# Taking the softmax exponentials of three attention kinds one step earlier in ScalarE's order

### Which function is being tuned?

```python
def first_block(...):                      # per layer
    proj = rms_norm(x, g) @ w_in
    o_sb  = stick_breaking_attention(...)  # 6 heads, no softmax
    o_mb  = moba_attention(...)            # 6 heads; at 256 tokens a causal softmax
    o_mem = memory_attention(...)          # 4 heads, softmax over 256 memory tokens
    x = x + concat([o_sb, o_mb, o_mem] * silu(gates)) @ w_out

def second_block(...):
    o_swa  = windowed_gqa_sink_attention(...)   # 16 heads, window, meta tokens and a sink
    o_diff = differential_attention(...)        # 8 heads
    # p = softmax(q k * scale + bias); a = p[0] - lam * p[1]; o = a @ v; then a norm per head
    h = h + norm((g_swa * (o_swa @ w_a) + g_diff * (o_diff @ w_b)) @ w_out)
    h = h + norm((silu(gate) * up) @ w_ffn_out)
```

### What was edited?

The tables of places lose the entry "soft" for the kinds mb, mem and diff. At "scores" ScalarE now computes the exponentials of these kinds, where before it did only the stick-breaking work there; "swa" keeps its place "soft". Nothing else differs: the same instructions run, with the same waits.

```diff
 SLOTS = {
...
-    "mb": dict(turn_qk=(2.5,), gate=(2.25, 4.25), scores=(3, 3), soft=(3.5, 3.5), turn_p=(4.5, 5), out=(5.5, 7),
+    "mb": dict(turn_qk=(2.5,), gate=(2.25, 4.25), scores=(3, 3), turn_p=(4.5, 5), out=(5.5, 7),
                turn_mix=(7.5,)),
-    "mem": dict(turn_qk=(1,), gate=(0.25, 2.25), scores=(1.75, 1.75, 4.25, 4.25), soft=(2.25, 2.25, 4.75, 4.75),
-                turn_p=(4, 5.25, 6.5, 7.5),
+    "mem": dict(turn_qk=(1,), gate=(0.25, 2.25), scores=(1.75, 1.75, 4.25, 4.25), turn_p=(4, 5.25, 6.5, 7.5),
                 out=(5.75, 6.75, 7.75, 8.75), turn_mix=(9.75,)),
...
-    "diff": dict(turn_qk=(1.5, 2.5), scores=(4.25, 4.25), soft=(4.75, 4.75), blend=(6.25,), turn_p=(7.75,), out=(8.75,),
+    "diff": dict(turn_qk=(1.5, 2.5), scores=(4.25, 4.25), blend=(6.25,), turn_p=(7.75,), out=(8.75,),
                  turn_mix=(9.75,)),
 }
...
                 elif what in ("scores", "soft"):
                     g = s["g"]
                     kind, j = g["kind"], s["j"]
-                    if (kind != "sb") != (what == "soft"):
+                    if (kind == "swa") != (what == "soft"):
                         continue

                     wait(act, s["p_free"])
```

### What did one profiled run look like?

One profiled execution on the slowest core, in us unless ns is written; L12 is line 12 of the kernel. 1 busy time (PEld: TensorE's weight loads), 2 busy tenths in 40 slices (PEclk: granted clock), 3 DMA queues, 4 the chain that ended last, 5 costly groups with the idle time before them and its releaser, 6 DMA issues.

```text
span 857.5 us, 12747 instructions
## 1 busy us (share of the span) xinstructions
PE 817.2 (95%) x4238; PEld 664.5 (77%) x4238; DVE 517.7 (60%) x741; ACT 488.2 (57%) x1026; POOL 135.9 (16%) x205
## 2 busy tenths in 40 slices
PE   8998998999999999789999999999998999999996
PEld 5877777777777887677778988778886788888885
DVE  5455465575676665766666667666676555455454
ACT  5676586466778654645665666554546443444343
POOL 2011021000233210253325354100000000000000
PEclk8999999999999999998999999999999999999999
DMA  8964543367667544652223344556655466556641
GB/s 241 275 174 143 148 155 113 109 185 208 187 211 234 147 145 118 182 142 79 75 74 112 111 130 133 163 171 219 205 167 164 156 196 205 187 174 194 203 142 50
DMA packets 147455, 137.78 MB, mean 161 GB/s; under 512 B 15184, under 2 KB 115808, under 8 KB 147392
## 3 DMA queue, kind: packets, MB, share of 16 engines
q1 hardware_dynamic: 145296, 129.89, 50.1%
q0 software_dynamic: 2096, 7.09, 3.1%
HBM read 135.90 MB, written 1.05 MB: 160 GB/s over the span
## 4 chain that ended last, share of the span: by engine, by line
PE 59%; ACT 3%; POOL 2%; DVE 2%; issue 2%; DVEq 0%; ACTq 0%; POOLq 0%
PE psum L1096 49%; PE psum L1062 4%; PE psum L1179 2%; PE psum L1282 1%; PE psum L1314 1%; POOL rtmp L1032 1%; ACT w_hi L1356 1%; DVE w_lo L1551 1%; POOL rtmp L1034 1%; POOL stage L1036 1%; POOL rtmp L1030 1%; ACT p_t L1501 1%; PE psum L1086 0%; DVE x L1584 0%; ACT p_t L1367 0%
## 5 line engine op out<-in xcount | busy, mean ns | idle before, releaser
L1551 DVE TENSOR_TENSOR w_lo<-raw,w_hi 128x1024 fp32r<-128x1024 f32 (+1 forms) x254 | 300.1, 1198 | 140.2 <-ACT w_hi L1356 100.2
L1356 ACT ACTIVATE w_hi<-raw 128x1024 fp32r<-128x1024 f32 (+1 forms) x254 | 252.7, 1016 | 63.4 <-PE psum L1096 46.7
L1096 PE MATMUL psum<-w_hi,h_hi 128*128 128x512 f32 (+1 forms) x656 | 260.3, 397 | 10.6 <-DVE h_lo L1605 9.5
L1096 PE MATMUL psum<-w_lo,h_hi 128*128 128x512 f32 (+1 forms) x656 | 248.2, 378 | 0.0
L1096 PE MATMUL psum<-w_hi,h_lo 128*128 128x512 f32 (+1 forms) x656 | 247.6, 377 | 0.0
L1096 PEld LDWEIGHTS psum<-w_hi,h_hi 128*128 128x128 f32 x656 | 124.8, 190 | 35.6 <-issue 14.4
L1096 PEld LDWEIGHTS psum<-w_lo,h_hi 128*128 128x128 f32 x656 | 124.5, 190 | 19.5
L1096 PEld LDWEIGHTS psum<-w_hi,h_lo 128*128 128x128 f32 x656 | 125.2, 191 | 16.0
L1096 PE MATMUL psum<-w_hi,m_hi 128*128 128x512 f32 x152 | 60.1, 396 | 3.1 <-DVE m_lo L1605 1.7
L1096 PE MATMUL psum<-w_lo,m_hi 128*128 128x512 f32 x152 | 59.3, 390 | 0.0
L1096 PE MATMUL psum<-w_hi,m_lo 128*128 128x512 f32 x152 | 59.2, 389 | 0.0
(11 more groups left out here) (175 smaller groups left out, 1031.1 us busy)
## 6 DMA issues: line engine op xcount, KB each, us to landing
raw<-in_w_in SPq DMA_DIRECT2D x112, 256.0 KB, 3.7
raw<-in_w_in SPq DMA_DIRECT2D x44, 512.0 KB, 4.4
raw<-in_w_ffn_in SPq DMA_DIRECT2D x88, 256.0 KB, 3.9
raw<-in_w_out SPq DMA_DIRECT2D x24, 512.0 KB, 3.3
raw<-in_w_in SPq DMA_DIRECT2D x64, 192.0 KB, 2.7
raw<-in_w_ffn_out SPq DMA_DIRECT2D x22, 512.0 KB, 4.6
raw<-in_w_mem_kv SPq DMA_DIRECT2D x8, 512.0 KB, 4.6
raw<-in_w_branch_swa SPq DMA_DIRECT2D x8, 512.0 KB, 3.4
```

What stands on the lines that cost most here:

```text
L1096: last = nc.tensor.matmul(psum[:, bank, 0:n], sx[name][:, c, t * P:(t + 1) * P], wx[:, u["slot"], kk, 0:n], start=u["first"] and kk == 0 a ...
L1356: nc.scalar.activation(w_hi[:, u["slot"], :, 0:n], raw[:, u["raw"], :, 0:n], ACT.Copy)\
L1551: nc.vector.tensor_tensor(w_lo[:, u["slot"], :, 0:n], raw[:, u["raw"], :, 0:n], w_hi[:, u["slot"], :, 0:n].bitcast(F32), ALU.subtract)\
```

### How fast was the old version?

| | |
|---|---|
| time, median of 3 runs | 859.31 us (859.18 to 860.04) |
| profiled execution | 859.31 us, span 857.5 us |
| mean granted TensorE clock | 0.985 |
| TensorE matmuls busy | 817.2 us (95%) |
| VectorE busy | 517.7 us (60%) |
| ScalarE busy | 488.2 us (57%) |
| GpSimd busy | 135.9 us (16%) |

### What did the forecast say?

TensorE, busy 817.2 of 857.5 us, was taken as the bound. Only the 2.7 us wait at o_st could shrink, so 859.3 minus 0 to 0.5 gave 859.1 us, range 857.2 to 861.2.

### What happened to the run time?

Slower: a run takes 0.7% more time than it did.

The change made the kernel slower: 864.83 us median against 859.74 us, a ratio of 1.007 with a 95% interval of 1.005 to 1.009. A ratio here rests on all executions and so is not the quotient of the two medians, which differ by 5.1 us. The forecast was no change, 859.1 us, with 861.2 us as its upper end.

A forecast was written before the change was run, and what follows sets the result against it.

The forecast's parts named there:

- What bounds the kernel: Whole kernel: TensorE is the bound, busy 817.2 of the span's 857.5 us against 488.2 us for ScalarE.
- None of this ends a TensorE wait now: Moba and diff: the delayed splits, evictions and statistics hold up no TensorE wait, as next projection weights are split ahead.
- The diff groups: Diff: exponentials fill a 3.24 us wait for the output matmul; the output's statistics start some 0.5 us late.
- The way to slower, 864 us: Late split in moba: TensorE runs out of weights; six groups add 5 us, to 864; slower by over 0.2%: 0.18.

### Why was the prediction wrong?

The main cause: in a few places, ScalarE's early exponentials pushed back something for which TensorE had almost no time to spare: a weight split behind the second pair of memory heads, the copy of the last windowed-attention (swa) probabilities behind the first differential (diff) exponentials, and the output's statistics in the diff groups. With memory attention alone taken early the kernel lost 4.0 us (863.78 us, ratio 1.0047), with diff alone 3.7 us (864.21 us, 1.0043), with moba alone nothing (859.1 us, 0.9994). With the second pair of memory heads of each layer and the first diff group put back, 6 jobs of 36, the kernel was at 1.0009 of the time before (0.9995 to 1.0024), where the whole change was at 1.007. The parts' sum by these ratios, 4.0 + 3.7 - 0.5 = 7.2 us, lies within the whole's 4.3 to 7.7 us (the interval's 0.5 and 0.9% of 859.74).

- **What bounds the kernel: right.** TensorE was named as the bound, and every loss shows as a TensorE wait or as a lower clock right after one; ScalarE's standing costs nothing by itself. With moba alone early it stood 25 us ahead of the exponentials, against 4.7 before, and the time did not move.
- **"None of this ends a TensorE wait now": the step that failed.** It argued that no row of waits names the exponentials and that TensorE never waits for w_hi or w_lo (the high and the low part of a split weight), and so put the cost of the early exponentials at nothing. A list of waits shows where there was no time to spare, not how much there is elsewhere. At four places there was less than the exponentials took; they follow.
- **The second memory pair in the second layer, 3.0 us in the profiled execution: not seen.** One weight split went behind its exponentials, and ScalarE did that split, the evictions after it and the next split later. VectorE's w_lo of the next split came at 280.12 instead of 278.14 us, and behind it, in VectorE's order, o_st (the scaled attention output) at 281.56 instead of 279.48 us and then the meta gates, some 1.4 us late beyond the 0.7 us by which the whole trace lagged there. TensorE never waited for the weights themselves. It waited 0.6 us for o_st and 0.8 for the gates (0.2 before), 1.2 us more, and then ran from 284 to 288 us at a granted clock of 0.57, with 13 matmuls where there had been 26: the other 1.8 us. The clock was down there in both profiles with this pair early, and in none of the other six.
- **The Trainium skill on the clock.** The page "TensorE: Matmul & The Clock Gate" (Part 1) gives two levels, 1.2 and 2.4 GHz, the lower one after idleness. On the levels the trace agrees: the 0.57 is nearly all at the lower one, behind 4 us in which TensorE was busy for 2.61. But idleness alone did not decide it: at 164 to 168 us TensorE was busy for 2.25 us before the change and 2.24 after, and the clock was then 1.00 before and 0.57 after. With moba alone early it was also down there (0.73), and that kernel was no slower.
- **The second memory pair in the first layer: not seen either.** There too a split and its w_lo came ahead, this time of m_lo (126.02 instead of 124.46 us), and TensorE waited 1.1 us for it. In the two profiles with this pair early the lag grew by 1.3 us at this wait.
- **The seam from swa to diff, 2.1 us: not looked at.** The copy of the last swa probabilities came behind the first diff exponentials (460.20 to 462.06 us), and TensorE waited 2.4 us for it instead of 0.3. With the first diff group put back the wait was 0.3 us again.
- **The diff groups: right direction, wrong size and wrong conclusion.** The statistics were foretold to start 0.5 us late and to cost nothing. They started 1.2 us after TensorE's last output matmul (478.29 to 479.49) instead of 0.4 (471.74 to 472.16), 0.8 us late, since a split of 0.86 us had moved in front of them too. TensorE waited 0.57 us in five of the groups, at turn_mix (its transposition of the gated diff output), so the time to spare there was only about 0.2 us.
- **A gain that was not foretold.** The same delay took VectorE's w_lo away from GpSimd's rotary work, and turn_qk (the transposition of the queries and keys) stopped waiting for GpSimd; so a group took 13.57 instead of 13.20 us, although 0.8 us were lost at turn_mix. With turn_mix half a unit later, which was worth nothing by itself (0.9999), a group took 12.75 us and the early diff exponentials cost nothing (859.87 us, 0.9999), though the 2.4 us wait at the seam was still there.
- **The way to slower, 864 us: nearly the time, by another way.** The prediction's strongest way to slower had the late split right, but laid it in moba and had TensorE run out of weights, so that its 864 us lie near the measured 864.83 by luck. Moba paid nothing: its exponentials did fill ScalarE's idle time, and the row of TensorE's waits for o_st in moba fell from 2.7 to 1.6 us.

How far the lower clock is paid in every execution stays open: five executions of the changed kernel took 864.43 to 867.61 us, at mean clocks between 0.983 and 0.989, and only one of each kernel was traced. The 1.8 us are what this trace shows, and not a price that the waits are shown to bring each time.

### What carries over to other kernels?

Where engines walk one list in order, moving a step earlier on an engine delays all that it overtakes; ask of each overtaken step who needs it next and how many tenths of a microsecond there are to spare, which the table of waits did not show here. Follow the delay through the second engine: here a late weight split hurt not through the weights, but through what stood behind them in VectorE's part of the list. And look at the seams between stages, where places that fit in the steady state meet others.

### What did the runs show of the hardware?

With the whole change, two waits of 0.6 and 0.8 us, close together, were followed by 4 us at a granted clock of 0.57; there the clock cost more (1.8 us) than the waits (1.2 us). It is not shown that the waits bring this about: two waits of 0.73 and 1.02 us stand at 164 to 169 us in all eight traces, and behind them the clock was down in three (the whole change, memory alone and moba alone early) and up in five. And VectorE's w_lo, which reads raw and w_hi from SBUF, and GpSimd's reads slow each other: in the diff groups the w_lo took 1.21 us beside the GpSimd operation L1034 and 0.96 us away from it. Over a stretch of these groups that operation took 836 ns on average before:

```profile
L1034 POOL TENSOR_TENSOR rtmp<-stage,cf 128x128 f32<-128x128 f32 x12 | 10.0, 836 | 0.0
```

and, with the diff exponentials early and turn_mix later, where the w_lo ran at another time:

```profile
L1034 POOL TENSOR_TENSOR rtmp<-stage,cf 128x128 f32<-128x128 f32 x12 | 5.4, 451 | 0.0
```

The Trainium skill's page "SBUF — State Buffer" (Who interferes with whom) says that a VectorE instruction with two SBUF inputs contends with a GpSimd instruction that reads SBUF. By that rule the operation is slow only beside such an instruction, and the trace agrees: 1.17 us beside the w_lo, 0.45 us away from it, and all six slow ones of the twelve before ran beside a w_lo.
